# RMS norms of a decoder step: how the root of the mean square gets into all partitions

### What is the reference?

```python
def rms_norm(x, g):
    xf = x.astype(jnp.float32)
    y = xf * lax.rsqrt(jnp.mean(xf * xf, axis=-1, keepdims=True) + RMS_EPS)
    return (y * g.astype(jnp.float32)).astype(x.dtype)

def decoder_layer(x, pe, mixer, ...):
    x = x + 0.5 * swiglu(rms_norm(x, g_ffn1), w1_gate, w1_up, w1_down)
    mixed, state = mixer(rms_norm(x, g_mix) @ w_in)      # indexer, sparse attention, short conv
    x = x + mixed @ w_out
    x = x + 0.5 * swiglu(rms_norm(x, g_ffn2), w2_gate, w2_up, w2_down)
    x = x + jax.nn.sigmoid(rms_norm(x, g_ple) @ w_ple_gate) * (pe @ w_ple_proj)
# and a last rms_norm(x, g_final)
```

### Which lines change?

One product with a 128x128 block of ones sums `ssq` over the channels and leaves the sum of each token in all partitions (bank 6). ScalarE takes the root of all 288 or 512 columns and writes it over `ssq`, VectorE takes the reciprocal there in place, and the scale steps read it from SBUF. "diag" and "spread" go from 14 of the 15 norms. Norm (0, 2), whose sums are taken long before its scale steps, keeps its old form. In the plan a woven norm has three groups of events where it had four.

```diff
     def norm(self, k, c, apart=False):
-        groups = [[("sums", k, c)], [("diag", k, c)], [("spread", k, c)] + [("scale", k, c, m) for m in range(4)], [("scale", k, c, m) for m in range(4, KT)]]
+        groups = [[("sums", k, c)], [("scale", k, c, m) for m in range(4)], [("scale", k, c, m) for m in range(4, KT)]]
...
+        def kept_small(k, c):
+            return (k, c) == (0, 2)
...
 # ScalarE, sums
-                A(rstd[:, c, 0, 0:q], ps[:, 7, 0:q], ACT.Sqrt, bias=eps[:, :], scale=1.0 / D).then_inc(rms_done, 1)
+                if kept_small(k, c):
+                    A(rstd[:, c, 0, :], ps[:, 7, 0:4], ACT.Sqrt, bias=eps[:, :], scale=1.0 / D).then_inc(rms_done, 1)
+                else:
+                    A(ssq[GROUP[c]][:, own(c)], ps[:, 6, 0:CH[c][1]], ACT.Sqrt, bias=eps[:, :], scale=1.0 / D).then_inc(rms_done, 1)
...
 # VectorE, sums
-                v.reciprocal(rstd[:, c, 1, 0:q], rstd[:, c, 0, 0:q]).then_inc(recip_done, 1)
+                if kept_small(k, c):
+                    v.reciprocal(rstd[:, c, 1, :], rstd[:, c, 0, :]).then_inc(recip_done, 1)
+                else:
+                    r = ssq[GROUP[c]][:, own(c)]
+                    v.reciprocal(r, r).then_inc(recip_done, 1)
...
 # VectorE, scale
-                dve.wait_ge(spread_done, n("spread", k, c))
+                if kept_small(k, c):
+                    dve.wait_ge(spread_done, 1)
+                else:
+                    dve.wait_ge(recip_done, n("sums", k, c))
                 v.scalar_tensor_tensor(out=xnf[g][:, m, own(c)], in0=x[g][:, m, own(c)], scalar=gain(k, m),
-                                       in1=ps[:, 6, 0:CH[c][1]], op0=ALU.mult, op1=ALU.mult).then_inc(xnf_done, 1)
+                                       in1=ps[:, 6, :] if kept_small(k, c) else ssq[g][:, own(c)], op0=ALU.mult, op1=ALU.mult).then_inc(xnf_done, 1)
...
 # TensorE, sums
+                if kept_small(k, c):
+                    for j, o in enumerate(starts(k0)):
+                        last = mm(ps[:, 7, j:j + 1], ssq[1][:, o:o + 128], ones[:, 0:1], start=True, stop=True)
+                    last.then_inc(sums_done, 1)
+                    return
                 if (k, c) == (1, 2):
-                    pe.wait_ge(o_done, n("o", 3, 7))
-                if (k, c) == (2, 2):
-                    pe.wait_ge(o_done, total("o"))
-                for j, o in enumerate(starts(k0)):
-                    last = mm(ps[:, 7, j:j + 1], ssq[GROUP[c]][:, o0 + o:o0 + o + 128], ones[:, 0:1], start=True, stop=True)
-                last.then_inc(sums_done, 1)
-
-            def spread(k, c):
-                pe.wait_ge(diag_done, n("diag", k, c))
-                wait(pe, xnf_done, 8 * (n("spread", k, c) - 1))
-                if (k, c) == (0, 2):
-                    pe.wait_ge(si_relu, 18)
-                if (k, c) == (1, 2):
+                    pe.wait_ge(xnf_done, n("scale", 0, 2, KT - 1))
                     pe.wait_ge(pt_done, n("ptr", 3, 7, 0))
                 if (k, c) == (2, 2):
                     pe.wait_ge(pt_done, total("ptr"))
+                mm(ps[:, 6, 0:k0], ones[:, :], ssq[GROUP[c]][:, own(c)], start=True, stop=True).then_inc(sums_done, 1)
+
+            def spread(k, c):
...
```

More of the change, by code:

```diff
@@ L245, in order @@
         second = flat(squares(0, 1))
-        ev = [("begin",)] + flat(squares(0, 0)) + [("weights", 0), ("sums", 0, 0), ("diag", 0, 0)] + second[:4] + [("spread", 0, 0)]
+        ev = [("begin",)] + flat(squares(0, 0)) + [("weights", 0), ("sums", 0, 0)] + second[:4]
         ev += scales(0, 0, range(4)) + second[4:] + scales(0, 0, range(4, KT)) + [("weights", 1)]
         first = self.two_chunks(0, range(FT))
-        ev += first[:1] + [("sums", 0, 1), ("diag", 0, 1)] + first[1:2] + [("spread", 0, 1)] + scales(0, 1, range(KT))
+        ev += first[:1] + [("sums", 0, 1)] + first[1:2] + scales(0, 1, range(KT))
         first, tail = first[2:-4], first[-4:]
@@ L509, in program @@
         ssq = [at("ssq_a", [128, WIDTH[0]], f32, FREE + 6144), at("ssq_b", [128, WIDTH[1]], f32, FREE + 8448)]
-        diag_free, diag_h = at("diag", [128, 4, 128], f32, FREE + 10496), at("diag_h", [128, 4, 128], f32, 60928)
+        diag_h = at("diag_h", [128, 4, 128], f32, 60928)
         sel_raw = at("sel_raw", [128, 2, 256], f32, FREE + 12544)
@@ L645, in in_psum @@
             return (k, c) not in ((1, 2), (2, 1), (4, 0), (4, 1))
-        def diag_of(k, c):
-            return diag_h if (k, c) == (0, 2) else diag_free
+        def kept_small(k, c):
+            return (k, c) == (0, 2)
         def q_rows(u):
@@ L895, in sums @@
                 act.wait_ge(memset_done, 1)
-                q = len(starts(CH[c][1]))
-                A(rstd[:, c, 0, 0:q], ps[:, 7, 0:q], ACT.Sqrt, bias=eps[:, :], scale=1.0 / D).then_inc(rms_done, 1)
+                if kept_small(k, c):
+                    A(rstd[:, c, 0, :], ps[:, 7, 0:4], ACT.Sqrt, bias=eps[:, :], scale=1.0 / D).then_inc(rms_done, 1)
+                else:
+                    A(ssq[GROUP[c]][:, own(c)], ps[:, 6, 0:CH[c][1]], ACT.Sqrt, bias=eps[:, :], scale=1.0 / D).then_inc(rms_done, 1)
             def scale(k, c, m):
@@ L1105, in sums @@
             def sums(k, c):
-                q = len(starts(CH[c][1]))
                 dve.wait_ge(rms_done, n("sums", k, c))
-                v.reciprocal(rstd[:, c, 1, 0:q], rstd[:, c, 0, 0:q]).then_inc(recip_done, 1)
+                if kept_small(k, c):
[3 more added lines that the diff above has]
+                    v.reciprocal(r, r).then_inc(recip_done, 1)
             def diagonals(k, c):
-                q = len(starts(CH[c][1]))
                 dve.wait_ge(recip_done, n("sums", k, c))
-                wait(dve, spread_done, n("diag", k, c) - 1)
-                for j in range(q):
-                    last = v.tensor_scalar(diag_of(k, c)[:, j, :], ident[:, 0, :], rstd[:, c, 1, j:j + 1], None, ALU.mult)
+                for j in range(4):
+                    last = v.tensor_scalar(diag_h[:, j, :], ident[:, 0, :], rstd[:, c, 1, j:j + 1], None, ALU.mult)
                 last.then_inc(diag_done, 1)
@@ L1713, in spread @@
                     pe.wait_ge(pt_done, total("ptr"))
+                mm(ps[:, 6, 0:k0], ones[:, :], ssq[GROUP[c]][:, own(c)], start=True, stop=True).then_inc(sums_done, 1)
+            def spread(k, c):
+                pe.wait_ge(diag_done, 1)
+                pe.wait_ge(rms_done, n("sums", 1, 1))
+                pe.wait_ge(si_relu, 18)
                 for j, o in enumerate(starts(CH[c][1])):
-                    last = mm(ps[:, 6, o:o + 128], ones[:, :], diag_of(k, c)[:, j, :], start=True, stop=True)
+                    last = mm(ps[:, 6, o:o + 128], ones[:, :], diag_h[:, j, :], start=True, stop=True)
                 last.then_inc(spread_done, 1)
@@ L1749, in sample_logits @@
                     pe.wait_ge(idx_relu, n("isc", 3, 3, 0))
+                if kc == 1:
+                    pe.wait_ge(rms_done, n("sums", 1, 1))
                 if kc < 8:
```

### What does the profiler show before the change?

One profiled execution on the slowest core, in us unless ns is written; L12 is line 12 of the kernel. 1 busy time (PEld: TensorE's weight loads), 2 busy tenths in 40 slices (PEclk: granted clock), 3 DMA queues, 4 the chain that ended last, 5 costly groups with the idle time before them and its releaser, 6 DMA issues.

```text
span 2565.1 us, 40748 instructions
## 1 busy us (share of the span) xinstructions
PE 2390.3 (93%) x15238; PEld 2104.2 (82%) x15238; DVE 1219.8 (48%) x3115; ACT 1096.7 (43%) x1824; POOL 913.7 (36%) x449
## 2 busy tenths in 40 slices
PE   6999999899998898888999988899999999999998
PEld 6999999868776666666886887788999988888887
DVE  4232223635775555543546667674433423322344
ACT  4222223643543333455454545775652323322432
POOL 4334333423442122221544332222224544544440
PEclk9999999999999999999999999999999999999998
DMA  5333332432335666111422221111223222333222
GB/s 173 99 120 110 95 111 83 144 132 70 119 95 149 183 193 176 50 50 50 144 81 78 92 74 50 50 50 59 64 64 113 84 95 94 108 99 96 95 81 79
DMA packets 157127, 253.36 MB, mean 99 GB/s; under 512 B 15105, under 2 KB 101378, under 8 KB 156930
## 3 DMA queue, kind: packets, MB, share of 16 engines
q1 hardware_dynamic: 154240, 247.02, 30.4%
q10 hardware_dynamic: 2690, 3.72, 0.4%
HBM read 240.34 MB, written 18.73 MB: 101 GB/s over the span
## 4 chain that ended last, share of the span: by engine, by line
PE 69%; DVE 11%; ACT 7%; issue 5%; SPq 3%; DVEq 2%; DMA 1%; POOL 1%; ACTq 0%
PE ps L1608 21%; PE ps L1610 20%; PE ps L1609 20%; SPq L754 3%; PE ps L1825 1%; PE ps L1807 1%; ACT w_hi L871 1%; POOL d_lo L797 1%; ACT L916 1%; DVE xnb_f L1121 1%; DVE ps L1138 1%; DVE s_hits L1416 1%; PE ps L1884 1%; PE ps L1756 1%; DMA raw<-in_w_gu 1%
## 5 line engine op out<-in xcount | busy, mean ns | idle before, releaser
L797 POOL TENSOR_TENSOR w_lo<-raw,w_hi 128x1024 fp32r<-128x1024 f32 x250 | 601.4, 2407 | 1071.9 <-ACT w_hi L871 1071.7
L1608 PE MATMUL ps<-xna_hi,w_hi 128*128 128x288 f32 x2000 | 602.6, 301 | 14.5 <-DVE xna_lo L1126 4.8
L1609 PE MATMUL ps<-xna_lo,w_hi 128*128 128x288 f32 x2000 | 595.1, 298 | 0.0
L1610 PE MATMUL ps<-xna_hi,w_lo 128*128 128x288 f32 x2000 | 594.9, 297 | 0.0
L1608 PEld LDWEIGHTS ps<-xna_hi,w_hi 128*128 128x128 f32 x2000 | 381.4, 191 | 27.4 <-issue 11.8
L1608 PE MATMUL ps<-xnb_hi,w_hi 128*128 128x512 f32 x1000 | 402.4, 402 | 0.0
L1610 PE MATMUL ps<-xnb_hi,w_lo 128*128 128x512 f32 x1000 | 392.5, 393 | 0.0
L1609 PE MATMUL ps<-xnb_lo,w_hi 128*128 128x512 f32 x1000 | 392.5, 392 | 0.0
L1609 PEld LDWEIGHTS ps<-xna_lo,w_hi 128*128 128x128 f32 x2000 | 381.4, 191 | 0.3
L1610 PEld LDWEIGHTS ps<-xna_hi,w_lo 128*128 128x128 f32 x2000 | 381.1, 191 | 0.0
L797 POOL TENSOR_TENSOR d_lo<-raw,d_hi 128x1024 fp32r<-128x1024 f32 x90 | 218.4, 2427 | 450.0 <-ACT d_hi L871 450.0
(11 more groups left out here) (322 smaller groups left out, 3523.4 us busy)
## 6 DMA issues: line engine op xcount, KB each, us to landing
raw<-in_w_gu SPq DMA_DIRECT2D x176, 512.0 KB, 3.5
raw<-in_w_d SPq DMA_DIRECT2D x88, 512.0 KB, 3.5
raw<-in_w_ring SPq DMA_DIRECT2D x74, 512.0 KB, 3.5
pages<-in_vk_pages SPq DMA_DIRECT2D x256, 128.0 KB, 2.8
idx_flat<-in_idx_pages SPq DMA_DIRECT2D x256, 32.0 KB, 2.4
idxp<-idx_flat SPq DMA_DIRECT2D x8, 1024.0 KB, 5.9
x_spill<-xa SPq DMA_DIRECT2D x4, 576.0 KB, 8.8
xa<-x_spill SPq DMA_DIRECT2D x4, 576.0 KB, 4.5
```

The costliest lines, as they stand in the source:

```text
L797: g_.tensor_tensor(lo[slot][:, :, :], raw[l % 2][:, :, :], hi[slot][:, :, :].bitcast(f32), ALU.subtract).then_inc(lo_done, 1)
L1608: mm(out, shi, mhi, start=first, stop=False)
L1609: mm(out, shi, mlo, start=False, stop=False)
L1610: return mm(out, slo, mhi, start=False, stop=last)
```

### What were the times without the change?

| | |
|---|---|
| time, median of 3 runs | 2567.49 us (2565.9 to 2568.02) |
| profiled execution | 2566.89 us, span 2565.1 us, mean granted TensorE clock 0.981 |
| TensorE matmul busy | 2390.3 us, 93% |
| VectorE busy | 1219.8 us, 48% |
| ScalarE busy | 1096.7 us, 43% |
| GpSimd busy | 913.7 us, 36% |
| chain that ended last, by engine | PE 69%, DVE 11%, ACT 7%, issue 5% |

### What did the forecast say?

TensorE, busy for 93% of the span, was taken to set the time. From 2567.5 us, minus 26 (saved products), minus 6 (diagonals wait), plus 13 (VectorE delay) gave 2548.5, so 2549 us; range 2537 to 2563 us.

### What happened to the run time?

The edit hardly moved the run time (+0.47%).

The changed kernel takes 2581.0 us (median of five runs, 2576.14 to 2582.2) beside 2567.56 us for the kernel before. The ratio is 1.0047 with a 95% interval of 1.0035 to 1.006: 0.5%, or 13 us, slower. The profiled execution has a span of 2580.4 us at a mean granted TensorE clock of 0.973, where the kernel before had 2565.1 us at 0.981.

What follows compares the result with a forecast made beforehand.

Steps and rivals of the forecast that it cites:

- TensorE's saved work: In 14 norms: ten of 288 columns give back about 1.8 us each, four of 512 about 2 us, together 26 us.
- The wait for the diagonals: TensorE's wait for the diagonals, 10.4 us in all, goes; 6 us of it were counted as gain.
- The reciprocal at some 8 ns per column: On VectorE, reciprocals of 288 or 512 columns take 2.4 and 4.2 us; reciprocal and diagonals took 0.86 us before.
- The last norm: At the last norm VectorE's extra work eats the gain: sums to first scale stays near 3.7 us.
- The scale steps, which now read two SBUF operands: Eight VectorE steps per norm slow down; such operations average 884 ns at 288 columns; part of 0.9 us lost per norm.
- The delay in the middle: In the middle norms, most VectorE delay hides behind products in flight; 0.9 us lost per norm, 13 us in all.
- The rival that ended slower: Long reciprocals and slowed scales hold up additions freeing TensorE's banks, over 2.5 us in each of 14 norms: 2575 us; chance 0.07.

### Why was the prediction wrong?

The prediction was 2549 us, 18 us faster, with a range of 2537 to 2563 us. Measured were 2581.0 us, 13 us slower (ratio 1.0047, interval 1.0035 to 1.006). The main cause is the place where the scale steps now find the factor: in SBUF, as a second SBUF operand, in place of PSUM. With the factor kept in PSUM, and product, root and the long reciprocal all as in the change, the kernel took 2559.4 us, 0.9959 of the kernel before. The place alone thus costs 0.88%, 23 us, and turns a gain into a loss. The long reciprocal is the second cause: cut to 4 columns, with the factor still in SBUF, the kernel took 2567.6 us (0.9994), 0.53% less than the change. With both edits it took 2547.9 us (0.9921), 1.26% less than the change: the second SBUF operand and the long reciprocals together cost 32 us, where the prediction counted 13.

Point by point:

- **TensorE's saved work, 26 us.** Right in kind, too large. The sum took the durations of matmul records, and records that follow each other overlap. From the start of the first record to the start of the next product, the sums of a 288-column norm held TensorE for 0.58 to 0.69 us in the middle of the kernel and the spread for as long, not 0.97 and 1.65 us, which were read in the last norm, where nothing followed and the clock was low. The new product holds it for 0.27 to 0.38 us (288 columns) and 0.56 us (512 columns). Added over all 14 norms that is 23.9 us before and 7.6 us after: 16 us, not 26. The product that follows was slowed as well (in one norm the next start came 0.35 us later where 0.13 is usual, and 0.22 after the old records); with this counted the saving is 15 us.
- **The wait for the diagonals, of whose 10.4 us 6 were counted.** No product waits for diagonals any more, but half of this wait came back under another name: in the first 50 us TensorE had waited 5.2 us for diagonals and 4.6 us for low parts, and now waited 12.9 us for low parts alone.
- **The reciprocal at some 8 ns per column, 2.4 and 4.2 us.** Right in kind and a little high: 1.95 and 3.35 us, which is (3352 - 1951) / 224 = 6.3 ns per column, six times the 1.04 ns per column of the scale steps. The Trainium skill, in "VectorE: DVE Perf Modes", section "Walkthrough: the 8-slice pipeline in each mode", says that reciprocal is an iterative divide with a repeat count of 8. The trace agrees that it is slow for its columns, with the factor of six over a scale step that is given above. The last norm came out as forecast: 3.7 us from sums to first scale were given, 3.76 measured (3.94 before).
- **The scale steps, which now read two SBUF operands.** The prediction saw that they would be slower, and priced this as part of 0.9 us per norm, 13 us in all. This is the step that failed: the place of the factor alone cost 23 us. On average the steps are 0.26 us longer, but it does not come on average: 25 of 112 are stretched, by up to 2.2 us each, always beside a GpSimd operation, and 28.6 us in all. In all 25 GpSimd was already at work when the step began; of the 22 steps that began first none was stretched. With the factor in PSUM none of 120 was stretched, though 64 ran beside GpSimd. The Trainium skill, "SBUF — State Buffer", section "Who interferes with whom", states that a VectorE instruction with two SBUF inputs contends with a GpSimd one that reads SBUF, since its second input comes through the read interface they share. It calls the contention for these shared ports an exclusive lock. The trace agrees: a step that started 0.5 us into a 2.78 us operation of GpSimd took 2.82 us and not 0.74, and each of the 25 ended 0.31 to 0.32 us (288 columns) or 0.55 us (512 columns) after the end of a GpSimd operation.
- **The delay in the middle, of which most was to hide behind products in flight.** Wrong. VectorE and ScalarE run their operations in the order of the plan, so a scale step that stands still also holds the high parts, and behind them the SiLU or the multiplication that frees a bank for TensorE. TensorE's waits for scaled tiles and for one such SiLU grew from 8.3 to 29.6 us. GpSimd was slowed as well: a low part at 288 columns took 964 ns at the median where it took 807, and 806 with the factor in PSUM.
- **The clock, not in the sum at all.** Around the 6.5 us pause of norm (3, 2) the granted clock was 0.57 in a stretch of 8 us, and 1.00 at the same work before. Over the span the mean fell from 0.981 to 0.973 in the two profiled executions, and from 0.978 to 0.975 on average over the executions on record (0.979 with the factor in PSUM). The same 12,312 high/low products kept TensorE busy for 10.4 us longer in the profiled execution (2131.6 against 2121.2 us; 2119.4 with the factor in PSUM). This fits the lower clock, and it accounts for most of the gap between TensorE's busy time, which fell by 4.3 us, and its norm work, which fell by 16.
- **The rival that ended slower: over 2.5 us lost in each of 14 norms, 2575 us.** It had a chance of 0.07. It named both causes, the long reciprocals and the slowed scale steps, but the path was another: they were to hold up the additions that free TensorE's banks, and TensorE's waits for these additions grew by 3.6 us only (27.8 to 31.4), where those for low parts and the SiLU grew by 21.3. That 2575 us lies near the 2581.0 us measured is therefore partly luck. What could have raised its chance was on the table: an operation with two SBUF operands that averaged 884 ns, where the fastest took 451.

The rival that the changed spots in the order of events are to blame is out: with the old spots put back the kernel took 2579.7 us, 1.0042.

What stays open: how the 23 us split between the waits themselves, the clock around them and the slower GpSimd operations; the runs moved all three together. Between the profiled executions of the change and of the kernel with the factor in PSUM (the fastest of its ten), the span differs by 29.3 us, of which 17.1 are TensorE's idle time and 12.1 its busy time. The gain with both causes removed, 20 us, is more than the 16 us of TensorE's saved work. Part of the rest may be the wait for the diagonals, which was not isolated.

### What carries over to other kernels?

Before an operand moves from PSUM to SBUF, look whether the instruction then reads two SBUF tensors and whether GpSimd is busy in the same stretch; if so, price the stalls one by one (here a step that began during a GpSimd operation ran on until 0.3 to 0.55 us after its end) and follow them through the in-order queues to TensorE, where a pause of some microseconds can cost more in clock: here 0.57 in the 8 us around a pause of 6.5 us. Price saved matmuls by the start of one to the start of the next in a steady stretch, with the product behind them, and not by the sum of their record durations. Replacing a reciprocal of one value per token by one of the whole broadcast block multiplies an operation that here runs at 6.3 ns per column.

### What did the runs show of the hardware?

- A scale step of VectorE with two SBUF operands that begins while GpSimd works waits until that operation is over: 25 of 27 such steps were stretched, up to 2885 ns at 512 columns, and ended 0.31 to 0.55 us after a GpSimd operation. Of 22 that began before GpSimd's operation none was stretched, and of 63 without overlap none. With one operand in PSUM 0 of 64 overlapping ones were, 50 of which began while GpSimd worked.
- It works the other way round too: a low part of GpSimd (two SBUF operands, 288 columns) that began while such a scale step ran took 954 to 1347 ns, and 784 to 808 ns when no VectorE operation was running at its start. With the factor in PSUM it took 795 to 842 ns beside scale steps.
- The reciprocal takes 1.95 us for 288 and 3.35 us for 512 columns, in SBUF, and 3.37 us for 512 in PSUM; it was never stretched beside GpSimd (1941 to 1955 ns at 288).
- A plain float32 product of 288 columns held TensorE for 0.27 to 0.38 us in two records, where the six one-column records of the old sums held it for 0.58 to 0.69 us. The product behind it was slowed: the start after it came 0.35 us later and not 0.13.
